# Unread products in TensorE's idle places, and a later turn of the first expert's SwiGLU rows, in a one-core transformer block with 32 experts

**Profile.** The page is one execution under the profiler, slowest core; times in us unless marked ns, Lnnn a source line. Parts: engine busy times, 40 slices in busy tenths (PEclk is TensorE's granted clock), DMA queues, the critical chain, the costliest instruction groups (busy, mean ns, idle before and its releaser), DMA issues.

```text
span 1333.8 us, 17493 instructions
## 1 busy us (share of the span) xinstructions
PE 1231.1 (92%) x5902; PEld 596.3 (45%) x5903; DVE 519.0 (39%) x617; ACT 335.3 (25%) x478; POOL 183.3 (14%) x370
## 2 busy tenths in 40 slices
PE   4899997985799998999999999999999999999994
PEld 1585776765243342434343434343434434343331
DVE  3467677657123342222233332222433314243333
ACT  1252333533121231211122212112212212221212
POOL 1323000014021010101011210010111101011000
PEclk9899889985799999999999999999999999999997
DMA  9767256637699999998899999979999999999993
GB/s 364 240 235 295 96 193 249 226 117 299 253 374 424 423 426 425 426 425 353 320 401 395 425 425 425 425 271 383 374 427 425 425 426 426 425 425 425 425 423 164
DMA packets 76262, 470.15 MB, mean 352 GB/s; under 512 B 7968, under 2 KB 8112, under 8 KB 25536
## 3 DMA queue, kind: packets, MB, share of 16 engines
q1 hardware_dynamic: 73408, 460.10, 85.2%
q0 software_dynamic: 2816, 9.55, 2.1%
HBM read 466.99 MB, written 2.62 MB: 352 GB/s over the span
## 4 chain that ended last, share of the span: by engine, by line
PE 83%; DMA 6%; DVE 5%; issue 2%; ACT 2%; SPq 1%; POOL 0%; ACTq 0%; DVEq 0%; POOLq 0%
PE bank L1781 36%; PE bank L1795 19%; PE bank L1533 9%; PE bank L1755 6%; DMA t_ring<-in_w 4%; PE bank L1840 3%; DMA t_ring<-in_w_ada 2%; PE bank L1810 1%; PE bank L1768 1%; DVE a_acc L1094 1%; SPq L582 1%; PE bank L1629 1%; PE bank L1823 1%; DVE t_ring_lo L469 1%; ACT t_ring_lo L460 1%
## 5 line engine op out<-in xcount | busy, mean ns | idle before, releaser
L1781 PE MATMUL bank<-t_ring,a_tok 128*64 128x512 f32 x1216 | 273.1, 597 | 2.8 <-DMA t_ring<-in_w 2.8
L1795 PE MATMUL bank<-t_ring,a_uT 128*64 128x512 f32 x1152 | 256.1, 597 | 14.1 <-issue 11.2
L1781 PE MATMUL bank<-a_more_ring,a_tok 128*64 128x512 f32 x1152 | 259.9, 600 | 0.0
L1395 DVE SCALAR_TENSOR_TENSOR a_ys_lo<-bank,a_share,a_ys_hi 64x512 fp32r<-64x512 f32 x128 | 90.5, 747 | 213.4 <-ACT a_ys_hi L1011 212.4
L1027 ACT ACTIVATE a_lin<-bank 128x512 f32<-128x512 f32 x64 | 38.2, 597 | 521.1 <-PE bank L1781 515.7
L1781 PEld LDWEIGHTS bank<-t_ring,a_tok 128*64 128x64 f32 x1216 | 85.4, 137 | 171.7 <-issue 171.7
L1795 PEld LDWEIGHTS bank<-t_ring,a_uT 128*64 128x64 f32 x1152 | 82.0, 137 | 174.5 <-issue 174.5
L1425 DVE TENSOR_SCALAR a_glu<-bank 128x512 f32<-128x512 f32 x64 | 41.8, 689 | 284.5 <-PE bank L1781 284.5
L1781 PEld LDWEIGHTS bank<-a_more_ring,a_tok 128*64 128x64 f32 x1152 | 78.9, 137 | 152.3 <-issue 152.0
L1011 ACT ACTIVATE a_ys_hi<-bank,a_share 64x512 fp32r<-64x512 f32 x128 | 80.4, 676 | 223.9 <-PE bank L1795 223.2
L1533 PE MATMUL bank<-t_ring_lo,a_hT 128*128 128x512 f32 (+1 forms) x288 | 97.9, 414 | 7.4 <-DVE a_mT_lo L1143 2.8
(11 more groups left out here) (270 smaller groups left out, 1231.7 us busy)
## 6 DMA issues: line engine op xcount, KB each, us to landing
t_ring<-in_w SPq DMA_DIRECT2D x256, 1024.0 KB, 14.7
a_more_ring<-in_w SPq DMA_DIRECT2D x128, 1024.0 KB, 15.1
t_ring<-in_w_ada SPq DMA_DIRECT2D x24, 1024.0 KB, 7.4
t_ring<-in_w_in SPq DMA_DIRECT2D x14, 1024.0 KB, 8.7
t_ring<-in_w_out SPq DMA_DIRECT2D x4, 1024.0 KB, 9.8
a_gates<-in_b_gate POOLq DMA_DIRECT2D x2, 1024.0 KB, 8.6
t_ring<-in_w_na_up SPq DMA_DIRECT2D x2, 1024.0 KB, 6.1
t_ring<-in_w_mla_up SPq DMA_DIRECT2D x2, 1024.0 KB, 7.0
```

Source lines behind the costliest of these rows:

```text
L1395: dve.scalar_tensor_tensor(ys_lo[rows, g, part], ps[4 + g][rows, :], share[rows, g, part:part + 1], ys_hi[rows, g, part].bitcast(F32), ALU ...
L1781: ins = pe.matmul(ps[2 * g + c // 2][h * HALF:(h + 1) * HALF], tok[:, g, k, x], w[:, c * BANK:(c + 1) * BANK], start=False, stop=(k == KD ...
L1795: ins = pe.matmul(ps[4 + g][rows * HALF:(rows + 1) * HALF], uT[:, g, 2 * (blk // 2) + k, blk % 2], w[:, k, part * BANK:(part + 1) * BANK], ...
```

**Old kernel.**

| what | value |
|---|---|
| median of three runs | 1333.01 us |
| the profiled execution's own time, its span | 1335.7 us, 1333.8 us |
| TensorE busy; mean granted clock of the core | 1231.1 us (92%); 0.958 |
| mean rate of the transfers, rate in the full slices | 352 GB/s, 425 GB/s |
| TensorE idle ahead of the first turn of `hT` (to 43.40 us) | 3.43 us |
| TensorE, from the end of the output projection to the turn of `h2T` (to 307.50 us) | 8.19 us idle |
| the first position product of the second tile of tokens | begins at 321.50 us |
| the first gather | from 327.59 us to 334.68 us, after 3.33 us idle |
| w2 products of the last expert | from 1305.94 us, after 3.56 us idle |
| last combination | from 1318.45 us, after 3.73 us idle, to 1323.5 us |

**Reference program.**

```python
mod = silu(c) @ w_ada + b_ada                      # six vectors: shift, scale, gate, twice
h = rms_norm(x, g_attn_pre) * (1 + scale_a) + shift_a
...                                                # neighbourhood attention, latent attention, gates
y = merged @ w_out
x = x + gate_a * rms_norm(y, g_attn_post)
h = rms_norm(x, g_ffn_pre) * (1 + scale_f) + shift_f
logits = h @ w_router + b_router                   # 256 x 32
top_vals, top_idx = top_k(logits, 4); gates = softmax(top_vals)
for e in range(32):                                # the tokens of each expert
    hcat = h[tokens of e] @ w1[e] + b1[e]          # 1024 -> 2048
    x_glu, x_lin = min(hcat[::2], 7), clip(hcat[1::2], -7, 7)
    u = x_glu * sigmoid(1.702 * x_glu) * (x_lin + 1)
    out[tokens of e] += gate * (u @ w2[e] + b2[e]) # 1024 -> 1024
x = x + gate_f * rms_norm(out, g_ffn_post)
```

**Modification.** A new function multiplies the identity by 512 columns of the constants into a bank that nobody reads until it is written anew, with no wait and no signal. It is called in seven places of TensorE's program: three products after the first modulation vectors and one after the turn of `hT`; seven ahead of the turn of `h2T`; two between the logits and the positions; three ahead of the first gather; three ahead of the last expert's w2 products and three ahead of the last combination. Besides, the turn of the first expert's SwiGLU rows is moved from behind its own w1 products to behind the second w1 unit of the second expert.

```diff
+            def keep_busy(bank_no, times):
+                for _ in range(times):
+                    pe.matmul(ps[bank_no][:], ident, con[:, 0:BANK], start=True, stop=True, skip_group_check=True)
+
             first_mods()
+            keep_busy(6, 3)
             turn_tile("hT", h, h_made, 1)
+            keep_busy(6, 1)
...
+            keep_busy(6, 7)
             turn_tile("h2T", h, h2_made, 1)
...
             MASK, GATE = 10, 12
+            keep_busy(6, 2)
             for tt in range(TT):
                 pe.wait_ge(mask_made, tt + 1)
...
                 pe.transpose(b[0:NE, 0:P], rt[:, GATE + tt], ident).then_inc(full_f, 1)
+            keep_busy(6, 3)
             pe.wait_ge(out_act, front_drains["act"])
...
-                turn_hidden(0, count)
+                first_count = count
...
                             w1_unit(slot_of(e, b, j), j, 1 - b, following)
+                            if j == 1 and first_step(e):
+                                turn_hidden(0, first_count)
...
+                    if last(e):
+                        keep_busy(0, 3)
                     pe.wait_ge(uT_made, r * NE + e + 1)
...
                 over_experts_i(pe, step, pair_of)
+                keep_busy(0, 3)
                 last_combination(flag(pair_i, NE - 1))
```

**After the run.** The edit saved 1.1% of the run time.

The changed kernel takes 1317.45 us (median of four runs, 1316.19 to 1321.06) against 1332.85 us before: a ratio of 0.9885, 95% interval 0.9864 to 0.9906, so 15.4 us less. The profiled execution has a span of 1314.3 us where the one before had 1333.8 us; its mean granted clock is 0.982 where it was 0.958.

The account below looks back on a forecast made before the run. Weight transfers at 425 GB/s bound the experts, so the stream's start and pauses count. About 10 us before it, 5 for the second pause, 3.5 to 4 at the end and 1 to 2 in front sum to about 20; predicted 1315 us, 1308 to 1325.

Parts of the forecast that it names:

- what counts is when the weight stream starts and whether it pauses: Through the experts: weight transfers run at 425 GB/s nearly throughout, TensorE almost always busy; two early pauses, until 341.45 us and 365 to 370 us.
- the moved turn closes the second pause, about 5 us: At 365 to 370 us: TensorE uses second-expert units behind a short wait for emptied banks, so weights keep moving; about 5 us.
- if the seven products hold the clock, the logits end 3.5 us earlier: Ahead of the first refill: the clock held after the 8.19 us idle stretch ends the 6.87 us logits about 3.5 us earlier.
- weak step: Clock between 308 and 335 us: logits and gather are narrow products, and TensorE busy 4.68 of 5 us still keeps 0.50.
- if it falls in the logits, the two and three products behind them cost 3 us and only some 10 us remain: Behind the logits: products at 1.7 us each overrun their gaps by about 3 us; some 10 us remain, near 1323 us.
- the stage's 10: Chain up to 341.45 us with clock held: logits 3.5, positions and turns 1, gather 3.5, bias and first unit 2 us.
- the first four products, 1 to 2 us: In the front half: the first four unread products may give 1 to 2 us.
- the tail, 3.5 to 4 us: At the end: last w2 products 7.0 us instead of 8.78, last combination loses half of its 5 us; together 3.5 to 4.
- the likeliest case: Before the first refill: the seven products ahead of the logits hold the clock, giving about 10 us.

**Why the prediction was right in its sum and wrong in two of its terms.**

**The outcome.** The forecast was 1315 us, with 1308 to 1325; measured were 1317.45 us against 1332.85. The cause is a pair. The unread products bring back TensorE's clock at the first gather and at the end. With the products alone, and the turn where it was, the kernel took 1322.61 us against 1333.59, 11.0 us less; the traces place 3.5 us of that ahead of the first refill of a weight slot and 3.4 us in the tail, and do not show that the other 4 are the products' doing. The later turn of the first SwiGLU rows takes away the second pause of the weight stream: with it alone the kernel took 1327.5 us, 6.1 us less.

**Step: what counts is when the weight stream starts and whether it pauses. Right.** The stretch from the second expert's first refill to the last expert's w2 products took 937.90 us before and 937.87 us after (938.0 us with the moved turn alone). What TensorE gained ahead of it was carried to the end: with the moved turn alone 6.5 us were won ahead of the stream and 6.1 us in the kernel's time. That the two stretches agree to 0.03 us is luck: the clock fell twice in the stream in either execution, and a fall there costs about 1.7 us; over eight profiled kernels, with one to three falls, the stretch took 935.0 to 938.8 us.

**Step: the moved turn closes the second pause, about 5 us. Right, a little low.** TensorE waited 6.7 us for the first SwiGLU and then ran at half clock. After the change it waits 1.74 us for the emptied banks, and the stretch between the two refills fell from 26.59 to 19.90 us, 6.7 us; 6.5 us in the kernel that has the moved turn alone.

**Step: if the seven products hold the clock, the logits end 3.5 us earlier. Wrong.** The clock was not held: it read 0.50 in 305 to 310 us and the logits took 6.87 us, as before. Without the seven products the span was 1314.1 us against 1314.3, so they are worth nothing. The prediction had named the clock through the logits as its weak step, but only as narrow products that let it fall, and the logits' narrowness alone did not: the seven ended at 299.5 us, and behind them TensorE had two idle stretches of 2.2 us with narrow turns between; with two unread products more between the two turned tiles and one ahead of the logits, the same narrow logits ran at 1.00 in 3.65 us. And even then only 1.5 of the 3.2 us reached the first refill.

The Trainium skill ("TensorE: Matmul & The Clock Gate", section "What's actually happening") says that the default state is the throttled one and that activity releases it. The trace agrees in part: the clock fell behind the seven products and was back at 1.00 by about 318 us, with those behind the logits. But TensorE was busy for 5.00 of 5 us in 305 to 310 and in 310 to 315 us as well, and the clock stayed at 0.50 there.

**Step: if it falls in the logits, the two and three products behind them cost 3 us and only some 10 us remain. Wrong.** The first of them do run at half speed, 3.76 us for two; but the clock is back by about 318 us, and the three ahead of the gather take 2.74 us at full clock. The gather began 0.3 us later behind the logits than before (15.30 us against 15.01), and that is all that they cost. So the gather took 3.8 us instead of 7.1, and the stretch to the first refill 30.44 us instead of 33.95. With the five left out the clock stayed at 0.50 through the gather and the stretch was 33.87 us. The forecast took the clock as all or nothing for this stage; the gain of it was 3.5 us, neither the 10 nor the loss of 3. (Its own sum for this case was loose too: 20 less the stage's 10 is 10 already, before 3 us of overrun are taken off.) Of the 10 us, the logits' 3.5 were 0, the 1 of positions and turns was a loss of 0.3, the gather's 3.5 were 3.3, and the 2 of bias and first unit were 0.5, because TensorE waited 2.02 us behind the gather and the clock fell again: it averaged 0.81 in 325 to 330 us.

**Term: the first four products, 1 to 2 us. Not refuted and not shown, though the profiled pair seems to say more.** They shorten or take away one fall of the clock and put TensorE 2.4 to 3.6 us ahead at 60 us. The profiled pair shows 5.8 us by the end of the front half, but the kernel with the moved turn and no product at all was 1.7 us ahead at the same place, and with the four alone 1.7 us. With the four alone the time was 1332.74 us against 1333.94, a ratio of 0.9991 (0.9976 to 1.0006), which fits 1 to 2 us and fits nothing as well.

**Term: the tail, 3.5 to 4 us. Right.** The last w2 products took 7.09 us instead of 8.78; from their start to the end of the span it took 24.40 us instead of 27.86, 3.5 us. All five profiled kernels with the products there took 24.4 to 24.5 us, the three without 26.9 to 27.9.

So the terms that missed cancelled out: 3.5 us where the likeliest case had 10 before the first refill, and 6.7 and 5.8 us where 5 and 1 to 2 stood, the last in good part by the luck of the profiled execution. That the sum came near is luck in this much. The profiled pair also flatters the change: the execution before took 1335.7 us, 2.9 above its median, and the one after 1316.19, 1.3 below, so the spans differ by 19.5 us and the medians by 15.4.

**What to carry to other kernels.**

Where a long stream of transfers follows a stage of short, waiting steps, the steps that stand between the full buffer and the first freed slot count in full; shorten those, and do not wait for one item's SwiGLU there if the next item's products can go first. Unread products are cheap in a wait, but their place decides: here five between the logits and the gather cost 0.3 us and gave 3.4 net, and seven that ended 7 us ahead of the logits gave nothing. Look for the next wait too: behind the gather TensorE waited 2.02 us with nothing in it, and the first unit ran at half clock again; products there were not tried. One profiled pair overstates or understates such a gain when the clock's falls differ between executions: line up several executions at the same operation first.

**What the runs showed of the hardware.**

- A busy TensorE did not bring the clock back everywhere. In the kernel without the five products it was busy for 5.00 of 5 us in 325 to 330 us, with the gather's products of 128 columns, and the granted clock was 0.50 throughout. The logits ran at 0.50 in 6.87 us in the changed kernel, and at 1.00 in 3.65 us in the one with three products more ahead of them.
- The falls of the clock in the attention half differ from one execution to the next: leads between the executions change by as much as 2.6 us there, with the same program up to that place. Ten runs of the kernel before on one chip had mean granted clocks of 0.957 to 0.964 and took 1330.38 to 1336.82 us. The Trainium skill ("TensorE: Matmul & The Clock Gate", section "What's actually happening") calls the number of slow matmuls run-variable for one and the same kernel. These executions agree.
- The weight stream of the experts took between 935.0 and 938.8 us in the profiled executions, with no edit in it. The clock falls there too, one to three times, in another place in each: w2 products of one expert took 8.78 us instead of 7.09, at 699.45 us before and at 938.79 us in the changed kernel. Twelve of the fourteen falls cost 1.7 us each, which is part of the 3.8; the rest stays open.
